# Gated linear attention and gated convolution on eight cores: decayed keys transposed by DMA instead of TensorE

### Which function is being tuned?

```python
h = rmsnorm(x, norm_g)                       # x: (8, 4096, 1024) float32
q, k, v, z_a, lr_f, lr_b, b_gate, c_gate, h_c, z_c = split(h @ w_in)
g_f = log_sigmoid(lr_f @ w_gk_f + b_gk_f) / 16      # per key column; g_b alike
o = gla(q, k, v, g_f) + flip(gla(flip(q), flip(k), flip(v), flip(g_b), strict))
# gla, chunked, 4 heads, dk 128, dv 256; b = cumsum(g) in the chunk:
#   att   = mask((q * exp(b)) @ (k * exp(-b)).T);  o = att @ v + (q * exp(b)) @ state
#   state = exp(b_last) * (state + (k * exp(-b)).T @ v)
y_a = rmsnorm_per_head(o) * silu(z_a)
y_c = b_gate * (conv3(c_gate * h_c) + conv_b) * silu(z_c)
out = rmsnorm(x + concat(y_a, y_c) @ w_out, final_g)
```

### What was edited?

The eight PE transposes per group and the two VectorE copies out of PSUM go; SyncE issues eight DMAs instead, one for each 128x128 block, from `kb` and `kf` straight to `ktokb` and `ktokf`, each with `transpose=True`. Their semaphore `keys_transposed` (16 for each DMA, 128 for a group) is waited for by TensorE before the backward products and by VectorE before it overwrites `kf` and `kb`. SyncE starts them when `kb` is written and the `S_lo` products of the group before have read `ktokb`. Scores now wait for `kf` and `kb` themselves, and bank 0 has one fill less per group.

```diff
-                number(0, ("T", r))
+        s_kt = sem("keys_transposed")
...
-                    def key_transposes(r):
-                        b = before(("T", r))
-                        e.wait_ge(*free(("k", r)))
-                        for j in range(4):
-                            e.transpose(psh[:, b, j * 128:(j + 1) * 128], kb[:, j * 128:(j + 1) * 128], ident[:])
-                        for j in range(4):
-                            ins = e.transpose(psh[:, b, 512 + j * 128:512 + (j + 1) * 128], kf[:, j * 128:(j + 1) * 128], ident[:])
-                        ins.then_inc(full_s[b], 1)
...
                     def scores(which, r):
                         e.wait_ge(*free(("q", r)))
+                        e.wait_ge(*free(("k", r)))
...
                     def bwd_products(which, r):
-                        e.wait_ge(*free(("T", r)))
+                        e.wait_ge(s_kt, 128 * (r + 1))
                         e.wait_ge(s_v, 2 * r + (1 if which == "S_hi" else 2))
...
                         vz_proj("vz_hi", r)
-                        key_transposes(r - 1)
                         scores("A0", r - 1)
                         q_proj(r)
                         bwd_products("S_hi", r - 1)
...
                 def k_decays(r):
                     e.wait_ge(*full(("k", r)))
                     e.wait_ge(s_Ei, r + 1)
+                    if r:
+                        e.wait_ge(s_kt, 128 * r)
                     e.tensor_tensor(out=kf[:], in0=ps[:, 3, :], in1=Ei[:, 0, :], op=ALU.mult)
                     e.tensor_tensor(out=kb[:], in0=ps[:, 3, :], in1=Ei[:, 1, :], op=ALU.mult).then_inc(free_s[3], 1)
-                def key_copies(r):
-                    g = group_of(r)
-                    e.wait_ge(*full(("T", r)))
-                    e.tensor_copy(out=ktokb[:], in_=psh[:, 0, 0:512].rearrange("p (j d) -> p j d", j=4))
-                    e.tensor_copy(out=ktokf[:, 4 * g:4 * g + 4, :],
-                                  in_=psh[:, 0, 512:1024].rearrange("p (j d) -> p j d", j=4)).then_inc(free_s[0], 1)
...
+                def transpose_keys(r):
+                    n = 4 * group_of(r)
+                    e.wait_ge(*free(("k", r)))
+                    if r:
+                        e.wait_ge(*full(("S_lo", r - 1)))
+                    for j in range(4):
+                        e.dma_start(out=ktokb[:, j, :], in_=kb[:, j * 128:(j + 1) * 128], transpose=True).then_inc(s_kt, 16)
+                    for j in range(4):
+                        e.dma_start(out=ktokf[:, n + j, :], in_=kf[:, j * 128:(j + 1) * 128], transpose=True).then_inc(s_kt, 16)
...
-                    for r in range(r0, r0 + NG - 2):
-                        store_t2(r)
+                    transpose_keys(r0)
+                    for r in range(r0, r0 + NG - 1):
+                        if r < r0 + NG - 2:
+                            store_t2(r)
+                        transpose_keys(r + 1)
```

More of the change, by code:

```diff
@@ L426, in _ @@
                     r = r0 + NG - 1
-                    key_transposes(r)
                     scores("A0", r)
@@ L879, in _ @@
                         scans(r)
-                        key_copies(r - 1)
                         score_merge("A0", r - 1)
@@ L889, in _ @@
                     r = r0 + NG - 1
-                    key_copies(r)
                     score_merge("A0", r)
```

### What does the profiler show before the change?

How to read it: one execution, slowest core, us unless ns; L and a number is a source line. 1 busy time by engine, 2 the same in 40 slices (tenths; PEclk the granted TensorE clock), 3 DMA queues, 4 the chain that set the end, 5 groups by cost and what they waited for, 6 DMA issues and landing times.

```text
span 1281.1 us, 23398 instructions; the slowest of 8 cores (1271.3 to 1281.1 us)
## 1 busy us (share of the span) xinstructions
PE 1187.3 (93%) x6384; PEld 577.5 (45%) x6384; DVE 776.6 (61%) x1313; ACT 696.0 (54%) x1553; POOL 416.1 (32%) x630
## 2 busy tenths in 40 slices
PE   1997999999999999999999999999999898889996
PEld 1453444444545444454544445444444344444442
DVE  2574766675656767666676776655776464353332
ACT  4775737774545677554557765556677343331211
POOL 2031342234545323355432334545232322120000
PEclk9998999999999999999999999999999899989998
DMA  9245304003231101332410105144344335656652
GB/s 218 82 128 145 116 21 104 34 34 77 68 92 51 46 34 51 61 88 65 98 36 34 50 18 120 67 152 157 67 111 145 107 116 206 200 212 205 215 202 93
DMA packets 57326, 132.18 MB, mean 103 GB/s; under 512 B 4944, under 2 KB 33776, under 8 KB 55408
## 3 DMA queue, kind: packets, MB, share of 16 engines
q1 hardware_dynamic: 49600, 97.04, 22.8%
q0 software_dynamic: 7600, 33.66, 11.0%
HBM read 101.41 MB, written 46.14 MB: 115 GB/s over the span
## 4 chain that ended last, share of the span: by engine, by line
PE 79%; DMA 7%; DVE 4%; issue 4%; ACT 3%; POOL 1%; SPq 1%; DVEq 0%; ACTq 0%; POOLq 0%
PE ps L287 29%; PE ps L358 17%; PE ps L492 15%; PE ps L344 4%; PE ps L338 4%; DMA xt<-x 3%; DMA x<-x 2%; DMA r<-w_out 1%; PE ps L299 1%; PE ps L391 1%; DVE t L717 1%; PE ps L401 1%; PE ps L458 1%; PE ps L443 1%; PE ps L453 1%
## 5 line engine op out<-in xcount | busy, mean ns | idle before, releaser
L287 PE MATMUL ps<-hT,wc 128*128 128x512 bf16 x2048 | 467.3, 382 | 3.7 <-DVE T L826 3.7
L287 PEld LDWEIGHTS ps<-hT,wc 128*128 128x128 bf16 x2048 | 199.0, 98 | 225.2 <-issue 14.5
L358 PE MATMUL ps<-whd,hT 128*128 128x512 bf16 x1024 | 232.7, 381 | 3.0 <-DVE t2r L800 3.0
L492 PE MATMUL ps<-wo,yt 128*128 128x512 bf16 x896 | 210.4, 388 | 0.0
L1024 POOL TENSOR_TENSOR yc<-t,sgz 128x512 bf16<-128x512 f32 x64 | 84.8, 1325 | 240.5 <-DVE t L720 236.5
L1060 POOL TENSOR_SCALAR sf<-T,Dall 128x256 bf16<-128x256 f32 x124 | 114.3, 922 | 128.0 <-DVE T L852 126.9
L358 PEld LDWEIGHTS ps<-whd,hT 128*128 128x128 bf16 x1024 | 98.0, 98 | 119.7 <-issue 13.0
L1052 POOL TENSOR_SCALAR sbs<-T,Dall 128x256 bf16<-128x256 f32 x124 | 113.0, 922 | 77.1 <-DVE T L826 75.0
L492 PEld LDWEIGHTS ps<-wo,yt 128*128 128x128 bf16 x896 | 88.3, 100 | 104.1 <-issue 9.0
L705 DVE TENSOR_TENSOR sgz<-ps,sgz 128x512 f32<-128x512 f32 x64 | 44.3, 692 | 142.2 <-ACT sgz L551 142.2
L926 DVE TENSOR_TENSOR r<-ps,x 128x512 f32<-128x512 f32 x64 | 44.0, 690 | 136.1 <-PE ps L492 95.5
(11 more groups left out here) (105 smaller groups left out, 1812.5 us busy)
## 6 DMA issues: line engine op xcount, KB each, us to landing
xt<-x SPq DMA_DIRECT2D x32, 512.0 KB, 5.7
x<-x SPq DMA_DIRECT2D x32, 512.0 KB, 5.8
out<-r POOLq DMA_DIRECT2D x32, 512.0 KB, 3.3
t_scratch<-t2r SPq DMA_DIRECT2D x24, 512.0 KB, 2.6
t2r<-t_scratch SPq DMA_DIRECT2D x24, 512.0 KB, 3.8
wc<-w_cv POOLq DMA_DIRECT2D x8, 1024.0 KB, 9.8
yT_scratch<-yc SPq DMA_DIRECT2D x64, 128.0 KB, 2.0
yt<-yT_scratch SPq DMA_DIRECT2D x16, 512.0 KB, 6.4
```

What stands on the lines that cost most here:

```text
L287: ins = e.matmul(ps[:, b, :], lhsT=wc[c % 2][:, part, k, :], rhs=hT[:, g, k, :], start=(k == 0), stop=(k == KC - 1))
L358: ins = e.matmul(ps[:, b + j, :], lhsT=hT[:, group_of(r), k, tt * 128:(tt + 1) * 128], rhs=whd[:, k, 256:768], start=(k == 0), stop=(k == ...
L492: ins = e.matmul(ps[:, b, :], lhsT=lhsT, rhs=wo[:, wo_at(c), half * 512:(half + 1) * 512], start=(c == 8), stop=(c == 7))
```

### What were the times without the change?

| | before |
|---|---|
| median of 3 runs | 1288.45 us (1287.84 to 1425.82) |
| the profiled execution's own time | 1282.62 us |
| its span, slowest core | 1281.1 us |
| TensorE matmuls busy (PE) | 1187.3 us (93%) |
| VectorE busy (DVE) | 776.6 us (61%) |
| ScalarE busy (ACT) | 696.0 us (54%) |
| GpSimd busy (POOL) | 416.1 us (32%) |
| PE's share of the chain that ended last | 79% |
| DMA's share of the same chain | 7% |
| mean granted TensorE clock, eight cores | 0.980 to 0.986 |

### What was predicted before the run?

TensorE was taken to bound the stage, with late DMAs now delaying S_hi. 1288 us plus 14 for 28 groups plus 18 for four head ends gave about 1320, raised to 1325 us for a likely dearer DMA; range 1280 to 1440.

### Faster or slower?

The kernel now needs 13.3% more time.

| | before | after |
|---|---|---|
| median | 1288.45 us | 1458.04 us |
| the profiled execution's own time | 1282.62 us | 1458.15 us |
| its span, slowest core | 1281.1 us | 1456.6 us |
| mean granted TensorE clock, eight cores | 0.980 to 0.986 | 0.933 to 0.940 |

The change makes the kernel slower: the ratio of the times is 1.1329, 95% interval 1.1305 to 1.1353.

A forecast was written before the change was run, and what follows sets the result against it.

The forecast's parts named there:

- The direction: Whole kernel: slower by over 2% at chance 0.58, within 2% at 0.41, faster by over 2% at 0.01.
- a deadline that the DMAs miss: Group loop: eight DMAs must issue and land within 7.8 us of kb; they were taken to need 8.5 to 9 us.
- TensorE bounds the stage: Head's groups: TensorE runs almost without a gap, one group of 512 tokens every 12.41 us.
- I take 8.5 to 9 us: Group loop: time from kb until the eighth block lands, assuming a block written transposed is likely dearer than a plain one.
- The bound from plain DMAs: SyncE's queue: eighth block lands no earlier than 6.8 us after kb, if transposing DMAs are no dearer than plain ones.
- a side case: Group loop: blocks one after the other at 1.4 us or more, wait over 11 us, time past 1390; no separate chance.
- the prediction's own sum: Whole kernel: 1288 + 14 for the loop + 18 for the head ends, about 1320 us, raised to 1325.
- After S_hi it takes 4.15 us until the next kb is done.: Group loop: step from S_hi products to next kb stays 4.15 us, making the period about 12.9 us.
- the 28 steps of the loop lost 134.7 us, not 14: Group loop: period grows to about 12.9 us, 0.5 us more for each of 28 groups, 14 us.
- Each of four heads loses about 4.5 us, 18 us.: Each head's last group: only 4.3 us from kb to S_hi to hide behind, so about 4.5 us lost, 18 us.
- About 0.5 us per group off TensorE.: Each group: removing eight transposes saves TensorE 0.4 to 0.8 us, about 0.5; over 32 groups some 16 us at most.

### Why was the prediction wrong?

The main cause, outright: a transposing DMA holds SyncE's queue for 1.23 us (1.20 us with half a block), eight of them follow one another in 10.0 us, and the first backward products of a group (S_hi) wait for all eight, though they need only the first four. They start 11.5 us after the backward keys (kb) are ready; the program around them hides about 8 us. With the same eight DMAs, a wait for the four needed blocks alone and two buffers for the keys, the kernel took 1314.9 us in place of 1458.0: 143 of the 170 us were these waits and what the waits cost in clock. With the same eight DMAs as plain copies, held 0.586 us each, it took 1304.5 us. The direction was forecast (slower, with a chance of 0.58), and so was the mechanism, a deadline that the DMAs miss; the sizes were not, and what the wait costs in clock had no term.

- *TensorE bounds the stage, and what counts is whether eight DMAs land before it comes to S_hi.* Right. The deadline was read as 7.8 us after kb (TensorE came to it 8.2 us after kb), and it decided the outcome: with four transposing DMAs per group, those of kb alone, the kernel took 1304.5 us, with eight 1458.0 us.
- *"I take 8.5 to 9 us" until the eighth block is there.* This is the term that failed. The bound from plain DMAs, 7 x 0.69 + 2.0 = 6.8 us, was a fair lower bound, but the addition for the transposition was a guess of about 2 us; it measured 4.7 us (11.5 us in all). 3.9 us of this are seven holds of 1.25 us in place of 0.69, the rest a landing of 2.3 us in place of 2.0 and the steps before the first issue and after the last landing. No trace of the kernel before had a transposing DMA, so no row could give this size. The Trainium skill's page "VectorE: DVE Perf Modes", section "The three transpose paths", gives 1309 ns for a 128x128 bf16 block by DMA; the trace comes near it with the 1232 ns for which a block held the queue, and the landing comes on top. The prediction did name blocks that go one after the other at 1.4 us or more, with a time over 1390 us, but only as a side case; it came true in kind, at 1.25 us. Put into the prediction's own sum (7 x 1.25 + 2.0 = 10.75 us until S_hi), 1.25 us gives about 1384 us, so the hold alone does not make 1458; the terms below do.
- *"After S_hi it takes 4.15 us until the next kb is done."* It took 5.5 us: the sum had no term for the clock that a wait costs. TensorE idles 3.3 us in the wait, and the granted clock in the 3.9 us behind it is 0.56, mostly the 1.2 GHz level, so the k projection takes 3.1 us in place of 1.9. With 14 additional matmuls in the wait the k projection was back at 1.9 us and the kernel took 1432.8 us. Over the loop the slower clock is 29 of the 31 us between S_hi and kb. Wait and clock together: 11.5 + 5.5 = 17.0 us of period where 12.9 was predicted; the 28 steps of the loop lost 134.7 us, not 14.
- *"Each of four heads loses about 4.5 us, 18 us."* It was 40.5 us in all: 7.8, 7.8 and 14.7 us at the three changes of head and 10.2 us at the end. The step from kb to S_hi took 7 to 9 us more each time, and at the very end the output projection waits 3.05 us for loads that stand behind the eight transposes in the same queue. 6.8 of the 14.7 us lie in the third head's loop over chunks (granted clock 0.96 in place of 1.00); why was not tried.
- *About 0.5 us per group off TensorE.* Only 0.17 us came back when nothing waited for the DMAs (period 12.24 us in place of 12.41). The step from kb to S_hi fell by 0.31 us, but from S_hi to the next kb it rose by 0.14 us, where the scores start 0.58 us after S_hi in place of 0.23. What holds them was not tried.
- What stays open: with the split wait and two buffers the kernel still takes 1.0195 (1.0176 to 1.0214) of the time before. By the traces of the slowest cores this lies at the three head changes (12.6 us) and at the end (13.1 us; 9.7 us in the median of the eight cores). Of the 12.6 us, 6.3 are a later S_hi (7.0 us after the start of kb in place of 4.8 to 5.0) and 5.6 the step from there to the first forward product, which waits for the blocks of the forward keys (kf). The end was not taken apart, nor the first step of the first head, while weights are being loaded (18.7 us in place of 13.3). Whether one DMA for four blocks would hold the queue for less than four DMAs was not tried.

### What carries over to other kernels?

When work moves from an engine to DMA, price it by the queue: number of instructions times the time one holds the issuing queue, plus one landing, against the time that the program has between producer and consumer at the tightest place (here 8 us in the loop and 4 at a head's end, against eight holds of 1.23 us and a landing of 2.3). A transfer that comes late cost twice here: over the loop 103 us in the wait and 29 us in TensorE's clock after it. Give each consumer a semaphore for what it reads, and a second buffer to the producer, before blaming the transfer: here that alone gave back 143 of 170 us. No kernel tried was faster than the one before; the nearest that still transposes all keys, with four of the eight blocks by DMA, took 1304.5 us against 1288.5.

### What did the runs show of the hardware?

- A transposing DMA of a 128x128 bf16 block inside SBUF held SyncE's queue 1.232 us (median) and landed 2.3 us after its issue; with 64 of the 128 key columns 1.197 and 2.3 us; a plain copy of the block 0.586 and 1.8 us. The Trainium skill's page "Advanced Engine Details and Errata", section "X-Bar Transpose (TRN2)", says that transposing DMAs are as fast as regular ones; for blocks this small the runs do not agree.
- After 3.3 us without matmuls the mean granted clock was 0.56 in the 3.9 us that followed, between its two levels; in the kernel with 14 more matmuls in that time it was 1.00 in the 3.9 us that followed. The mean over the span fell from 0.980 to 0.986 before the change to 0.933 to 0.940 after it.
- In the first group of the first head, with two weight loads of 1 MB in flight (DMA engines 93% busy from 196 to 212 us after the change), the step from kb to kb took 19.3 us with the eight transposing DMAs and still 17.9 us with plain copies, against 13.3 us before; in the other heads plain copies took 11.3 to 11.5 us.
